# Merge, output projection, second norm and queries of a hybrid block, made for 256 tokens at a time: the first piece inside the recurrence loop, the others between the value sums

### What is the reference?

```python
def mixer(h, lp, h0_f, h0_b):
    z = h @ lp['w_in']
    zf, zx, zy, zga, zgb = jnp.split(z, [F, F + R, F + 2 * R, F + 2 * R + D], axis=-1)
    y_a = fourier_mix(zf) @ lp['w_fourier']
    xc = centred_dwconv(zx, lp['conv_w'], lp['conv_b'])
    hf, hb, hTf, hTb = rglru_bidir(xc, lp, h0_f, h0_b)
    y_b = ((hf + hb).astype(h.dtype) * jax.nn.gelu(zy)) @ lp['w_lru_out']
    merged = jax.nn.sigmoid(zga) * y_a + jax.nn.sigmoid(zgb) * y_b
    return merged @ lp['w_out'] + lp['b_out'], hTf, hTb

def peer_block(xb, wq, keys, u_tab, v_tab):
    q = (xb @ wq).reshape(T, PEER_HEADS, 2, PEER_HALF_DIM).astype(jnp.float32)
    s = jnp.einsum('thpd,hpkd->thpk', q, keys.astype(jnp.float32))
    sv, si = lax.top_k(s, PEER_TOPK)
    ...
    top_s, pos = lax.top_k(cand, PEER_TOPK)
    eidx = jnp.take_along_axis(cidx, pos, axis=-1)
    g = jax.nn.softmax(top_s, axis=-1)
    u = jnp.take(u_tab, eidx, axis=0)
    act = jax.nn.gelu(jnp.einsum('thkd,td->thk', u, xb).astype(jnp.float32))
    v = jnp.take(v_tab, eidx, axis=0)
    return jnp.einsum('thk,thkd->td', (g * act).astype(xb.dtype), v)

def reference(...):
    ...
    h = modulate(rmsnorm(x, norm1_g[layer]), sh1[:, None], sc1[:, None])
    mix, _, _ = mixer(h, lp, hTf, hTb)
    x = x + g1[:, None] * mix
    h2 = modulate(rmsnorm(x, norm2_g[layer]), sh2[:, None], sc2[:, None])
    x = x + g2[:, None] * peer(h2, peer_wq[layer], peer_keys[layer], peer_u[layer], peer_v[layer])
    return rmsnorm(x, final_g)
```

### Which lines change?

A piece is 256 tokens, two tiles, and there are four of them. The gates and `zy` of the first piece are projected inside the loop over the heads of the recurrence; after it come the first piece's recurrence branch, merge, output projection, norm and queries, and then the gathers. The same work of the other three pieces is put between the groups of value sums, at fixed slots (`Z_AT` to `Q_AT`: the first of them in slots 0 to 13, the second in 14 to 30, the third in 31 to 47). Each piece reads the weights `w_in` (three parts), `wf`, `wl`, `w_out` and `wq` again, 64 chunks in all, through one ring of five places; `x`, the layer's `h`, the scan's result and the Fourier rows lie in DRAM meanwhile and are read back piece by piece. The `v` ring has 7 places where it had 8, the `v` gathers follow 128 + 40 gathers behind, and the value mask, the token's row in PSUM and its staging copy have one place each where they had two. `turn` moved from between groups 30 and 31 of a tile's sums to the third quarter of slot 1, and `copy_vidx` from slot 0 to the end of slot 1.

Constants and places:

```diff
-    VRING = 8
+    VRING = 7
+    WRING = 5
...
-    LEAD = 24
-    NWQ = 5
+    LEAD = 40
...
+    NP = NT // 2
+    N2 = 2 * P
+    CHUNKS = 64
+    GROUP0 = (P + LEAD) // 4
+    LAST = 8 * NT + 13
+
+    Z_AT, G_AT, MIX0_AT, MIX1_AT = [None, 0, 14, 31], [None, 2, 16, 33], [None, 6, 21, 38], [None, 6, 23, 40]
+    READ0_AT, X1A_AT, X1B_AT = [None, 7, 22, 39], [None, 7, 24, 41], [None, 8, 25, 42]
+    TURN_AT, Q_AT = [None, 9, 26, 43], [None, 10, 27, 44]
     NF = NT // 2
     ME = 4
...
+        ring = [wgt[:, a:a + D] for a in (1024, 2560, 4608, 6144)] + [yT_flat[:, 3 * D:4 * D]]
...
+        piece_buf = [tiles8(lru[:, 0:2048]), tiles8(lru[:, 2048:4096])]
...
-        w_mask = [hT_flat[:, 0:4096], yT_flat[:, 0:4096]]
-        h2_cur = [wgt[:, 3584:4608], wgt[:, 4608:5632]]
...
+        w_mask = hTh_flat[1]
...
```

SyncE, the loads of weights through one ring of five places, and the reloads for the later pieces:

```diff
+            def load_chunk(n):
+                p, c, s = n // CHUNKS, n % CHUNKS, n % WRING
+                if n >= WRING:
+                    used, count = chunk_used(n - WRING)
+                    sp.wait_ge(used, count)
+                if c >= 48:
+                    sp.dma_start(tiles8(ring[s]), t_in["wq"][c - 48]).then_inc(ring_loaded[s], 16)
+                elif c >= 40:
+                    sp.dma_start(ring[s].rearrange("p (k n) -> p k n", k=2), t_in["w_out"][c - 40]).then_inc(ring_loaded[s], 16)
+                else:
+                    if p == 0:
+                        kind, d = (c % 4, c // 4) if c < 32 else (4, c - 32)
+                    else:
+                        kind, d = (0, c) if c < 8 else (1 + (c - 8) % 4, (c - 8) // 4)
+                    if kind == 3:
+                        sp.dma_start(ring[s][:, 0:G * P].rearrange("p (k n) -> p k n", k=G), t_in["wf"][d]).then_inc(ring_loaded[s], 16)
+                    elif kind == 4:
+                        sp.dma_start(tiles8(ring[s]), t_in["wl"][d]).then_inc(ring_loaded[s], 16)
...
+            def load_late(p):
+                if p == 2:
+                    sp.wait_ge(yb_stored, 16)
+                    sp.wait_ge(h_stored, 16)
+                else:
+                    sp.wait_ge(yb_done, 8 * p)
+                at = (p - 2) * N2
+                sp.dma_start(hT_late, hs_dram[:, :, at:at + N2]).then_inc(h_late_loaded, 16)
+                sp.dma_start(yb_late, yb_dram[:, :, at:at + N2]).then_inc(yb_late_loaded, 16)
...
```

GpSimd:

```diff
                     pool.wait_ge(vidx_ready, i + 1)
+                if n == 0:
+                    pool.wait_ge(merge_done, 16)
                 if n >= VRING:
                     pool.wait_ge(v_used, n - VRING + 1)
...
-            pool.wait_ge(x1_stored, 16 * NT)
-            pool.wait_ge(h2_ready, NT)
+            pool.wait_ge(merge_done, KD)
...
```

ScalarE:

```diff
+                    sigmoids(0, r - 2)
...
+            def sigmoids(p, d):
+                if p >= 1 and d >= 2:
+                    act.wait_ge(merge_done, 8 * p + d - 1)
+                elif p >= 1:
+                    act.wait_ge(merge_done, 8 * p)
+                act.wait_ge(gb_done, 8 * p + d + 1)
+                nc.scalar.activation(sga0[:, d, :] if p == 0 else sig_a[d % 2], ga_bank(p, d), ACT.Sigmoid).then_inc(ga_read, 1)
...
+                act.wait_ge(vidx_ready, i + 1)
+                if i == 0:
+                    act.wait_ge(mask_zeroed, 1)
+                else:
+                    act.wait_ge(v_used, P * i)
...
```

VectorE:

```diff
+            def weigh_yb(p, r, n):
+                dve.wait_ge(zy_read, 8 * p + r + n)
+                if p >= 2 and r == 0:
+                    dve.wait_ge(yb_late_loaded, 16 * (p - 1))
+                TT(yb_of(p)[:, r:r + n, :], yb_of(p)[:, r:r + n, :], gz_of(p)[:, r:r + n, :], ALU.mult).then_inc(z_ready, n)
...
+            def merge(p, d):
+                a = sga0[:, d, :] if p == 0 else sig_a[d % 2]
+                b = sgb0[:, d, :] if p == 0 else sig_b[d % 2]
+                if p >= 1:
+                    dve.wait_ge(ga_read, 8 * p + d + 1)
+                    dve.wait_ge(yb_done, 8 * p + d + 1)
+                    TT(a, a, ya_bank(p, d), ALU.mult).then_inc(ya_read, 1)
+                dve.wait_ge(gb_read, 8 * p + d + 1)
+                dve.wait_ge(yb_done, 8 * p + d + 1)
+                TT(b, b, yb_bank(p, d), ALU.mult).then_inc(yb_read, 1)
+                dve.drain()
+                TT(buf_of(p)[:, d, :], a, b, ALU.add).then_inc(merge_done, 1)
...
+                if h == 0 and f + 1 < NF_ALL:
+                    rank_experts(f + 1)
...
-                if h == 0 and 1 <= i <= NT:
-                    copy_vidx(i - 1)
...
+                if h == 1 and 1 <= i <= NT:
+                    copy_vidx(i - 1)
...
```

TensorE:

```diff
-            def project_zx(r, u, loads):
-                pe.wait_ge(w_loaded[u], 16 * (G // 2) + 32 * loads)
+            def project_zx(r):
+                u = r % 2
+                pe.wait_ge(w_loaded[u], 16 * (G // 2) + 16 * (r // 2 + 1))
                 pe.wait_ge(zx_copied, r + 1)
-                project(bank[2][:, 0:TC], w_a[u], slice(0, TC))
                 for j in range(NH):
-                    last = project(bank[j][:, :], w_a[u], slice(TC + j * H, TC + (j + 1) * H))
-                last.then_inc(zx_done, 1)
-
-            def project_zy(r, u):
-                pe.wait_ge(zy_read, r + 1)
-                for j in range(NH):
-                    last = project(bank[3 + j][:, :], w_b[u], slice(TC + j * H, TC + (j + 1) * H))
-                last.then_inc(zy_done, 1)
+                    project(bank[j][:, :], w_a[u], hTh[:, j])
+                if r >= 4:
+                    pe.wait_ge(ya_read, r - 3)
+                if r >= 3:
+                    make_ya(0, r - 3)
+                project(bank[2][:, 0:TC], w_a[u], hTc).then_inc(zx_done, 1)
...
+            def make_ga(p, d):
+                w = chunk(4 * d + 1 if p == 0 else CHUNKS * p + 8 + 4 * d)
+                if p == 0 and d > 0:
+                    pe.wait_ge(gb_read, d)
+                if p >= 1 and d == 0:
+                    pe.wait_ge(zy_read, 8 * p + 8)
+                if p >= 1 and d >= 2:
+                    pe.wait_ge(gb_read, 8 * p + d - 1)
...
+            def mix(p, j):
+                n, h, kk = CHUNKS * p + 40 + j, j // 4, j % 4
+                pe.wait_ge(ring_loaded[n % WRING], 16 * (n // WRING + 1))
+                w = ring[n % WRING].rearrange("p (k n) -> p k n", k=2)
+                if j == 0:
+                    pe.wait_ge(merge_done, 8 * p + 8)
+                if j == 4 and p == 0:
+                    pe.wait_ge(zx_copied, R + 1)
+                if j == 4 and p >= 2:
+                    pe.wait_ge(mix_read, 4 * p + 2)
+                for k in range(2):
+                    for t in range(2):
+                        last = mm(mix_bank(p, h, t)[:, :], buf_of(p)[:, 2 * kk + k, t * P:(t + 1) * P], w[:, k, :],
+                                  start=(kk == 0 and k == 0), stop=(kk == 3 and k == 1), skip_group_check=True)
+                last.then_inc(w_out_used, 1)
...
+            def beside_lru(d):
+                make_zy(0, d)
+                make_ga(0, d)
+                make_gb(0, d)
+
+            project_zx(0)
+            pe.wait_ge(y_copied, G)
+            for r in range(R):
+                if r + 1 < R:
+                    project_zx(r + 1)
+                if r + 1 == R:
+                    make_ya(0, R - 3)
+                lru_gates(r, r % 2, r // 2 + 1)
+                if r >= 1:
+                    beside_lru(r - 1)
+            make_ya(0, R - 2)
+            beside_lru(R - 1)
+            make_ya(0, R - 1)
+            pe.wait_ge(gate_read, 12 * R + 3)
+            for d in range(KD):
+                make_yb(0, d)
+            for j in range(8):
+                mix(0, j)
+            for n in range(4):
+                transpose_h2(0, n)
             query(0)
-            for c in range(1, NQ):
+            for c in range(1, 16):
                 query(c)
...
-            turn(0)
-            for i in range(NT):
-                if i >= 1:
-                    pe.wait_ge(acc_copied, i)
-                pe.wait_ge(mask_ready, i + 1)
-                for g in range(32):
-                    if g == 30 and i + 1 < NT:
-                        turn(i + 1)
-                    add_group(i, g)
...
+            def front_step(f, q):
+                for p in range(1, NP):
+                    if Z_AT[p] <= f < Z_AT[p] + 2:
+                        make_zy(p, 4 * (f - Z_AT[p]) + q)
+                    if G_AT[p] <= f < G_AT[p] + 4:
+                        d = 2 * (f - G_AT[p]) + q // 2
+                        if q % 2 == 0:
+                            make_ga(p, d)
+                            make_gb(p, d)
+                        else:
+                            make_ya(p, d)
+                            make_yb(p, d)
+                    if f == MIX0_AT[p] and MIX1_AT[p] == f:
+                        mix(p, 2 * q)
+                        mix(p, 2 * q + 1)
+                    elif f == MIX0_AT[p]:
+                        mix(p, q)
```

(191 more changed lines are left out.)

642 lines of the change are left out of this document (324 added, 318 removed).

### What does the profiler show before the change?

How to read it: one execution, slowest core, us unless ns; L and a number is a source line. 1 busy time by engine, 2 the same in 40 slices (tenths; PEclk the granted TensorE clock), 3 DMA queues, 4 the chain that set the end, 5 groups by cost and what they waited for, 6 DMA issues and landing times.

```text
span 4060.8 us, 27992 instructions
## 1 busy us (share of the span) xinstructions
PE 2901.4 (71%) x7912; PEld 941.6 (23%) x7912; DVE 2251.5 (55%) x5167; ACT 571.4 (14%) x891; POOL 1974.2 (49%) x2070
## 2 busy tenths in 40 slices
PE   6999999999988346656566666665666565665777
PEld 2444444444777300000000000000000000000111
DVE  4425540002467786667657666765766676676300
ACT  3046540001212100001001000100100000010000
POOL 1000000002233467767767776766777676677665
PEclk8999999999999667777777776777777777678799
DMA  7311011113599899989989998998999899899998
GB/s 266 117 37 39 15 51 40 36 55 114 201 353 344 288 363 409 409 347 409 409 347 407 409 409 338 409 409 346 409 409 409 351 409 409 345 409 409 382 368 315
DMA packets 348518, 1218.29 MB, mean 300 GB/s; under 512 B 42039, under 2 KB 58551, under 8 KB 346718
## 3 DMA queue, kind: packets, MB, share of 16 engines
q0 software_dynamic: 294912, 1073.87, 67.4%
q1 hardware_dynamic: 36270, 103.53, 7.0%
q10 hardware_dynamic: 17200, 39.33, 2.6%
HBM read 1195.58 MB, written 21.00 MB: 300 GB/s over the span
## 4 chain that ended last, share of the span: by engine, by line
PE 31%; DMA 29%; DVE 17%; POOL 13%; issue 7%; ACT 1%; DVEq 1%; ACTq 0%; SPq 0%; POOLq 0%
DMA xs<-in_u,eidx 17%; DMA lru<-in_v,vidx 12%; PE bank L1135 10%; DVE wgt L1028 10%; POOL lru L497 7%; PE h_psum L1135 6%; POOL xs L486 6%; PE bank L1301 5%; PE bank L1268 3%; PE bank L1338 3%; PE h_psum L1204 1%; DVE cand_rep L1005 1%; DVE cand_rep L1008 1%; PE bank L1109 1%; DVE picked L1011 1%
## 5 line engine op out<-in xcount | busy, mean ns | idle before, releaser
L1028 DVE SCALAR_TENSOR_TENSOR wgt<-xs,h_psum 128x1024 bf16<-128x1024 f32 x1024 | 1232.9, 1220 | 546.9 <-DMA xs<-in_u,eidx 513.6
L486 POOL DMA_INDIRECT xs<-in_u,eidx x1024 | 966.3, 944 | 609.9 <-DVE wgt L1028 346.3
L1338 PE MATMUL bank<-lru,hT 128*32 128x512 f32 x2048 | 847.1, 894 | 536.8 <-DMA lru<-in_v,vidx 533.1
L497 POOL DMA_INDIRECT lru<-in_v,vidx x1024 | 967.4, 945 | 447.0 <-issue 254.1
L1338 PE MATMUL bank<-lru,yT 128*32 128x512 f32 x2048 | 794.4, 831 | 441.1 <-DMA lru<-in_v,vidx 436.1
L474 POOL TENSOR_TENSOR xs<-xs,wgt 128x1024 f32<-128x1024 f32 x8 | 20.5, 2594 | 877.9 <-DVE wgt L937 877.9
L1338 PEld LDWEIGHTS bank<-lru,hT 128*32 128x32 f32 x2048 | 126.4, 133 | 1252.3 <-DMA lru<-in_v,vidx 1066.8
L1338 PEld LDWEIGHTS bank<-lru,yT 128*32 128x32 f32 x2048 | 120.9, 128 | 1111.3 <-DMA lru<-in_v,vidx 965.1
L1135 PE MATMUL bank<-hT,wgt 128*128 128x512 f32 (+1 forms) x896 | 366.8, 568 | 10.8 <-ACT lru L639 4.9
L1301 PE MATMUL bank<-ybT,hT 128*128 128x256 f32 x1024 | 243.9, 394 | 0.0
L1135 PEld LDWEIGHTS bank<-hT,wgt 128*128 128x128 f32 x896 | 171.5, 192 | 200.7 <-issue 188.5
(11 more groups left out here) (210 smaller groups left out, 2286.8 us busy)
## 6 DMA issues: line engine op xcount, KB each, us to landing
hT<-in_wq ACTq DMA_DIRECT2D x59, 512.0 KB, 8.8
ybT<-in_w_mod SPq DMA_DIRECT2D x10, 2048.0 KB, 8.1
wgt<-in_w_in SPq DMA_DIRECT2D x36, 512.0 KB, 4.0
xs<-in_u,eidx POOLq DMA_INDIRECT x1024, 10.8
lru<-in_v,vidx POOLq DMA_INDIRECT x1024, 10.7
key_scores<-hT ACTq DMA_DIRECT2D x32, 256.0 KB, 10.0
wgt<-key_scores SPq DMA_DIRECT2D x64, 128.0 KB, 6.3
hT<-in_w_mod SPq DMA_DIRECT2D x2, 2048.0 KB, 18.6
```

The costliest lines, as they stand in the source:

```text
L486: pool.indirect_dma_start(out=u_slot[s % URING], out_offset=None, in_=t_in["u"], in_offset=bass.IndirectOffsetOnAxis(ap=eidx[:, at:at + 1] ...
L497: pool.indirect_dma_start(out=v_slot[n % VRING], out_offset=None, in_=t_in["v"], in_offset=bass.IndirectOffsetOnAxis(ap=vidx[:, at:at + 1] ...
L1028: STT(dot_junk[k % 2], u_slot[s % URING], 1.0, h2_psum[i % 2][:, :], ALU.mult, ALU.mult, accum_out=dots[:, (f % 2) * TOPK + k:(f % 2) * TO ...
L1338: last = mm(bank[h][32 * j:32 * j + 32, :], w_mask[i % 2][:, j * 1024 + g * 32:j * 1024 + (g + 1) * 32], v_slot[s][:, h * H:(h + 1) * H], ...
```

### How fast was the old version?

| | before |
|---|---|
| time, median of 3 runs | 4059.41 us (4054.02 to 4063.62) |
| profiled execution | 4062.65 us, span 4060.8 us |
| PE busy | 2901.4 us (71%) |
| DVE busy | 2251.5 us (55%) |
| POOL busy | 1974.2 us (49%) |
| ACT busy | 571.4 us (14%) |
| moved by DMA | 1218.29 MB, of it 1073.87 MB by the gathers' queue |
| mean granted clock | 0.82 |

### What was predicted before the run?

From the first gather on, the DMA engines were taken to bound the kernel. The terms 4059 - 400 + 160 - 90 + 60 were given as 3770 us, rounded up to 3775; range 3690 to 3900 us.

### What happened to the run time?

The edit saved 6.2% of the run time.

| | before | after |
|---|---|---|
| time, median | 4057.69 us (4054.02 to 4063.62, 4 runs) | 3807.24 us (3805.20 to 3808.11, 4 runs) |
| ratio after to before | | 0.9381 (0.9364 to 0.9397) |
| span of the profiled execution | 4060.8 us | 3806.3 us |
| moved by DMA | 1218.29 MB | 1308.80 MB |
| PE, DVE busy | 2901.4, 2251.5 us | 2726.8, 2269.5 us |

What follows compares the result with a forecast made beforehand.

Steps and rivals of the forecast that it cites:

- the start: Stage before the first gather: making 256 tokens first lets that gather leave near 690 us, 400 us earlier.
- its 117 us from the end of the recurrence loop to the gather: After the loop: recurrence branch 30 us, output projection 30, norm waits some 10, and 47 up to the first gather.
- The loop: Recurrence loop, ending at 570 us: swaps `zy` of 1024 tokens for about as many matmul columns, keeps its length.
- The price of the bytes: Later three pieces: re-read weights, about 22 MB each, plus about 12 MB spilled rows, 78 MB; 160 us counted.
- the first slots as cheap in bytes: Slots before the `v` gathers: half the first piece's share falls where slices stand below 409 GB/s; 160 us counted, not 190.
- The hold-up at a tile's start: VectorE held some 20 us behind `turn` at a tile's start; earlier `turn` wins most of 7 × 20 us, say 90.
- Waits in order on TensorE: Gate slots: TensorE's work may exceed the DMA's time, and in-order waits between engines add; 60 us together.
- the strongest way to a slower time: 48 slots with pieces: TensorE's weight-ring waits starve the `v` ring, 15 us each, 720 us, about 4450 us; slower 0.04.

### Why was the prediction right: the start is 410 us earlier, and re-read weights give half of it back?

The main cause of the gain is the order of the work. Before, the merge, output projection and norm of all 1024 tokens stood ahead of the first gather, with the DMA engines at 60 GB/s, while the retrieval behind is limited by just those DMA engines (share 0.99, 392 GB/s, where `u` and `v` gathers run together). TensorE was busy 469 of the 475 us of that stage. Made for 256 tokens first, they let the first gather out at 682 us where it was 1092, 410 us earlier. No run has the early start alone; it is read from the two traces, and with the other terms below it adds up to the time. The prediction had the gather near 690 us, 400 us earlier, and its 117 us from the end of the recurrence loop to the gather were 127. The loop, forecast to keep its length, came out 13 us shorter: its last sum is made at 555 us, where it was made at 567.

**The price of the bytes: right in kind, sized a little low.** The prediction took 78 MB more and 160 us of path. The kernel moves 90.5 MB more; the spilled rows were put at 12 MB and are about 21 (10.5 MB more are written, 21.00 to 31.49, and read back), and the weights at 66 and are 69. The measure for the price is the kernel before with only the start of a tile arranged anew (`v` gathers 16 further behind, `turn` and `copy_vidx` moved as in the change), which has the same number of slots in each stretch. The change makes the stretch of `u` and `v` gathers 213 us longer (2256 to 2468) and the one of `u` alone 28 us shorter (385 to 357), 184 together from unrounded times. The 213 us are the bytes: 997 - 911 = 86 MB at 404 GB/s, the rate of both. Bytes alone are enough for that: 67 MB of loads that nothing reads, added to that kernel, made it 162 us slower, and with seven eighths of the re-read weights away, 83 MB, and the rest spread over the partitions, the changed kernel took 3679 us for 3807. The 28 us the prediction did not have: it took the first slots as cheap in bytes, and they were, but VectorE also stopped waiting there for ScalarE behind the later tiles' queries (66 us before, 1 us after). That this wait is the whole reason was not tried alone.

**The hold-up at a tile's start: over-sized.** Here VectorE stood behind TensorE's `turn`, which stood behind value sums, about 20 us seven times, of which the prediction took 90 us as won. Alone on the kernel before, the new arrangement won 53 us (4006.0 for 4059). Three things were missed. The seventh wait lies behind the last `u` gather and is still there, 41 us long in the tail, so only six were won. The slots behind a hold-up ran faster than the mean, so that the whole stretch gained some 70 us by its rate (404 for 392 GB/s). And following 16 gathers further behind moves one slot's gathers, 42 us of the fast stretch, to its slower neighbours, where they cost 31 and 23 us: 12 us lost.

**Waits in order on TensorE: wrong.** The prediction charged 60 us for TensorE's load in the gate slots and for engines that wait on each other. With seven of eight matmuls of the later pieces' projections and queries taken out (three of four in the Fourier branch's), the kernel took 3814 us, not less than 3807. TensorE has the time: in slots 27 to 37 it is busy 76% and still the DMA engines stand at 1.02. The waits themselves stayed in that run; that they cost nothing either shows in the rate, 404 GB/s over the long stretch both with the pieces and without them. VectorE waited 701 us for `u` rows in the long stretch, and no more than 5 us for any other thing:

```profile
DVE wgt L1233 <- DMA xs<-in_u,eidx: 701.0, 490, 4.2
```

**The tail: not seen.** A `v` ring of 7 costs nothing while `u` and `v` gathers are both in flight (2363 us for 2368 in the kernel before with a ring of 7), but when only `v` gathers are left it sets the pace: 1.67 us each for 1.49. With that one number changed, the kernel before took 24 us more (4083 for 4059); over the 168 gathers of the tail it is 31 us here. It was not in the sum, and the 60 us of waits in the sum were not in the kernel.

**The sum.** 4059 - 400 + 160 - 90 + 60 is 3789, not the 3770 that stood in the prediction; the slip took 19 us off. (The 4450 us of its slower way is the sum of 3789 with 720 in place of the 60.) With the sizes as measured on the profiled spans, step by step through the kernel that has only the new start of a tile: 4061 us - 56 for that start of a tile = 4005; - 412 for the first gather (1094 to 682 us), + 213 - 28 for the bytes, + 31 for the ring and - 2 at the end give 3807, to the rounding the 3806 of the trace. Each is a difference of two traces; the start of a tile and the shorter ring were also run alone. Start and bytes were each within 25 us of the forecast, and the errors elsewhere, 34 us too much won at the tiles' starts and 29 us too much charged for waits and ring together, nearly cancel. That they do is luck: the 60 us stood for waits that were not there, and the ring's 31 us were in no term.

What the strongest way to a slower time asked for, a starved `v` ring in the slots with pieces, did not come: the weights' loads landed in 6.8 us (median), and the DMA rate never fell below 398 GB/s in a slice that lies wholly in the long stretch.

### What carries over to other kernels?

Where a stage that is limited by DMA waits for one limited by TensorE, cut the work into pieces and let the first piece open the second stage; here the rest then ran beside it at no cost in engine time, and its price was its bytes at the DMA rate, spilled rows included, where the DMA engines were full. Take a hold-up's price from the rate over the whole period, not from the longest slot, since the slots behind it run faster. Check what a shorter ring does where its stream runs alone: the cost does not show where another stream keeps the queue full.

### What did the runs show of the hardware?

- Which 16 rows a small load takes matters to others in flight. The same bytes in the same packets, from rows 0 to 15 into partitions 0 to 15, cost 38 us more (3717.5 us) than from every eighth row into every eighth partition (3679.3 us), and the gathers' packets took 0.1535 and 0.1514 us. The Trainium skill, SBUF — State Buffer, section "Door 1: The DMA port swizzle", states that the partition's number picks one of 16 ports: by its formula partitions 0 to 15 lie on 4 ports, every eighth partition on 8. The direction agrees with it; the port itself is not in these traces, and the rows read from DRAM changed as well.
- The DMA share read 1.02 at 404 GB/s and also at 383 GB/s with the loads landing in 16 neighbouring partitions: a full share does not say at which rate.
- Gathers and loads together ran at 404 GB/s over 2468 us, and no slice passed 410 GB/s. The Trainium skill, HBM Reference, section "Specifications (TRN2)", states about 425 GB/s for a core that streams alone and about 358 for each of two; the trace is near the former, 5% below it.
- TensorE was granted a lower clock where it had less to do: in slots 27 to 37 the mean was 0.87 of the full 2.4 GHz with all matmuls (busy 413 of 544 us) and 0.77 with most of those of the pieces away (335 of 546). Both are means between its levels of 1.2 and 2.4 GHz, and the stretch took as long.
- With only `v` gathers in flight, each took 1.49 us with a ring of 8 and 1.67 us with a ring of 7; both make a round trip of nearly 12 us.
